# Moving filler products between three gaps of a recurrence, and one weight quad's preparation one tile later

## The edit

`filled` maps the 24 places of a head's recurrence to 16 shares: a chunk's first and second place get one sixteenth of the 44 steps each (2.75 on average, before 1.83), and its third place gets none. `early` of the last head keeps its places. In block 0 of either MLP, ScalarE's `hi_quad` of quad 1 moves from the second tile to the third, behind `hi_tile` of that tile's successor; on GpSimd `lo_quad(1)` follows it and `quad_sums(2)` comes after the tiles. In the other blocks nothing moves.

```diff
+def filled(place):
+    return 2 * (place // 3) + min(place % 3, 2)
...
                 hi_tile(layer, 4 * b + n + 1)
                 if b == 0 and n == 1:
                     hi_quad(layer, 0)
-                if n == 1:
+                if n == (1 if b else 2):
                     hi_quad(layer, 4 * b + 1)
...
                         quad_sums(0)
                         lo_quad(0)
                         quad_sums(1)
-                    if n == 1:
+                    if n == (1 if b else 2):
                         lo_quad(4 * b + 1)
-                        quad_sums(4 * b + 2)
+                        if b:
+                            quad_sums(4 * b + 2)
+                if b == 0:
+                    quad_sums(2)
                 for d in range(4 * b + 2, min(4 * b + 5, QUADS)):
                     lo_quad(d)
...
             left = 96 - start
 
             def fill(place):
-                dense(head, start + left * place // 24, start + left * (place + 1) // 24)
+                dense(head, start + left * filled(place) // 16, start + left * filled(place + 1) // 16)
                 if last:
                     early(early_done(place + 9), early_done(place + 10))
```

## The program it belongs to

```python
def sq_relu_mlp(h, w_up, w_down):
    u = jax.nn.relu(h @ w_up)
    return (u * u) @ w_down

# gated DeltaNet, for each head, chunk after chunk
def step(S, inp):
    u_c, w_c, qd_c, kd_c, a_c, dl_c = inp
    v_new = u_c - jnp.einsum('nhck,nhkv->nhcv', w_c, S)
    o_c = jnp.einsum('nhck,nhkv->nhcv', qd_c, S) + jnp.einsum('nhcj,nhjv->nhcv', a_c, v_new)
    S = S * dl_c[..., None, None] + jnp.einsum('nhck,nhcv->nhkv', kd_c, v_new)
    return S, o_c
```

## Baseline

| | |
|---|---|
| time, median of 3 runs | 2639.41 us (2639.4 to 2643.42) |
| profiled execution: its own time, its span | 2645.77 us, 2643.9 us |
| mean granted TensorE clock, share of full speed | 0.987 |
| TensorE (PE) busy | 2566.5 us, 97% |
| VectorE (DVE) busy | 1584.5 us, 60% |
| ScalarE (ACT) busy | 933.2 us, 35% |
| GpSimd (POOL) busy | 430.1 us, 16% |
| chain that ended last, share on PE / DVE | 83% / 9% |

### Its profile

One profiled execution on the slowest core, in us unless ns is written; L12 is line 12 of the kernel. 1 busy time (PEld: TensorE's weight loads), 2 busy tenths in 40 slices (PEclk: granted clock), 3 DMA queues, 4 the chain that ended last, 5 costly groups with the idle time before them and its releaser, 6 DMA issues.

```text
span 2643.9 us, 53268 instructions
## 1 busy us (share of the span) xinstructions
PE 2566.5 (97%) x22862; PEld 2439.6 (92%) x22862; DVE 1584.5 (60%) x3076; ACT 933.2 (35%) x1920; POOL 430.1 (16%) x380
## 2 busy tenths in 40 slices
PE   7999999998999989999999999999998999999998
PEld 7899999997699989999999998876898999999997
DVE  6777777777476356555654634657754565556545
ACT  5545444344142123322332413446522232222322
POOL 0000000000400232243321000003102332434200
PEclk9999999998899999999999999999999999999999
DMA  3111011134221111111112233326111111111111
GB/s 144 57 51 42 27 42 43 50 130 170 85 74 41 41 48 49 49 49 49 49 49 64 77 104 123 112 84 218 42 41 49 41 52 46 57 49 49 49 41 65
DMA packets 85474, 178.25 MB, mean 67 GB/s; under 512 B 21809, under 2 KB 49705, under 8 KB 84521
## 3 DMA queue, kind: packets, MB, share of 16 engines
q1 hardware_dynamic: 76233, 162.60, 19.2%
q10 hardware_dynamic: 9008, 12.26, 1.5%
HBM read 143.83 MB, written 36.24 MB: 68 GB/s over the span
## 4 chain that ended last, share of the span: by engine, by line
PE 83%; DVE 9%; ACT 3%; POOL 2%; issue 1%; DMA 1%; SPq 0%; ACTq 0%; DVEq 0%; POOLq 0%
PE psum L2897 8%; PE psum L2895 8%; PE psum L2896 8%; PE psum L2925 6%; PE psum L2924 6%; PE psum L2926 6%; PE psum L2465 5%; PE psum L2466 5%; PE psum L2467 5%; PE psum L2539 3%; PE psum L2540 3%; PE psum L2541 3%; PE psum L2740 2%; PE psum L2491 2%; PE psum L3014 1%; PE psum L3015 1%
## 5 line engine op out<-in xcount | busy, mean ns | idle before, releaser
L2925 PE MATMUL psum<-c_lo,d_hi 128*128 128x258 f32 x1344 | 380.0, 283 | 0.0
L2924 PE MATMUL psum<-c_hi,d_hi 128*128 128x258 f32 x1344 | 379.8, 283 | 0.0
L2926 PE MATMUL psum<-c_hi,d_lo 128*128 128x258 f32 x1344 | 379.7, 283 | 0.0
L1331 POOL TENSOR_TENSOR d_lo<-d_raw,d_hi 128x1024 fp32r<-128x1024 f32 x96 | 205.8, 2167 | 628.9 <-ACT d_hi L1092 628.9
L2539 PE MATMUL psum<-x_hi,w_hi 128*128 128x352 f32 (+1 forms) x768 | 272.1, 354 | 2.6 <-DVE pre L1497 2.6
L2895 PE MATMUL psum<-x_hi,t_hi 128*128 128x258 f32 x896 | 254.1, 284 | 8.1 <-DVE t_lo L2038 8.1
L2895 PE MATMUL psum<-x_hi_b,t_hi 128*128 128x258 f32 x896 | 254.0, 284 | 7.9 <-DVE t_lo L2038 7.9
L2897 PE MATMUL psum<-x_hi_b,t_lo 128*128 128x258 f32 x896 | 254.6, 284 | 0.0
L2897 PE MATMUL psum<-x_hi,t_lo 128*128 128x258 f32 x896 | 254.5, 284 | 0.0
L2924 PEld LDWEIGHTS psum<-c_hi,d_hi 128*128 128x128 f32 x1344 | 254.4, 189 | 0.0
L2926 PEld LDWEIGHTS psum<-c_hi,d_lo 128*128 128x128 f32 x1344 | 254.3, 189 | 0.0
(11 more groups left out here) (428 smaller groups left out, 6611.1 us busy)
## 6 DMA issues: line engine op xcount, KB each, us to landing
w_raw<-in_w SPq DMA_DIRECT2D x86, 512.0 KB, 3.7
t_raw<-in_w_up SPq DMA_DIRECT2D x56, 512.0 KB, 3.5
d_raw<-in_w_quad SPq DMA_DIRECT2D x48, 512.0 KB, 3.5
q_tile<-scratch_q SPq DMA_DIRECT2D x24, 256.0 KB, 3.2
scratch_att<-o_out ACTq DMA_DIRECT2D x32, 132.0 KB, 2.9
x<-in_x SPq DMA_DIRECT2D x8, 516.0 KB, 8.8
s_state<-in_s_rec_in SPq DMA_DIRECT2D x2, 2048.0 KB, 15.1
out_s_rec<-s_state SPq DMA_DIRECT2D x8, 512.0 KB, 2.6
```

Source lines behind the costliest of these rows:

```text
L1331: pool.tensor_tensor(d_lo[:, d % 3, part], d_raw[:, d % 3, part], f(d_hi[:, d % 2, part]), ALU.subtract).then_inc(sem("quad_ready"), L.add ...
L2924: mm(out, whi, uhi, start=p in (1, 5, 2) and kk == 0, stop=False, skip_group_check=True)
L2925: mm(out, whi, ulo, start=False, stop=False, skip_group_check=True)
L2926: done = mm(out, wlo, uhi, start=False, stop=kk == 1, skip_group_check=True)
```

## Expected

TensorE, busy 97% of the span, was taken to bound the kernel at both places of the change. The sum was 2639.4 + 24 (recurrence) - 16 (MLP) = 2647 us, slower by 0.3%, with a range of 2635 to 2654 us.

## Measured

Run time stayed within half a per cent, up by 0.4%.

| | before | after |
|---|---|---|
| time, median | 2639.41 us | 2650.83 us |
| profiled span | 2643.9 us | 2648.8 us |
| granted clock, mean | 0.987 | 0.992 |

The ratio of after to before is 1.004, with a 95% interval of 1.0026 to 1.0054: slower by 7 to 14 us.

What follows compares the result with a forecast made beforehand.

Steps and rivals of the forecast that it cites:

- The state's update lies open: Recurrence, emptied third place: TensorE waits some 0.49 us for the new state, 7 x 7 = 49 times, +24 us.
- Larger shares of filler in the first two places have little to win: Recurrence, first two places: more dense steps there gain little, since waits for the first vz sum to 1.5 us.
- The weight tile's low part comes in time when the second quad is prepared a tile later: MLP: TensorE's 8 us wait per layer for the low part goes, -16 us, a little less if VectorE is slowed.
- The strongest way to the other side: Recurrence: state's wait mostly hidden, 0.15 us instead of 0.49; 7 us against 16 gives 2630 us; faster by over 0.2%: 0.15.

## Looking back

### Why the prediction was right

**The outcome's main cause.** With its third place empty, every chunk of the first seven heads leaves TensorE 0.49 us with nothing to do until VectorE has written the state with which the next chunk begins (0.56 us at a head's end). Moving the filler alone took the kernel from 2642.3 to 2667.2 us; leaving a single dense step in that place, beside the rest of the change, took it to 2622.6 us. The MLP part of the change is a gain by itself: with it alone the kernel took 2623.8 us. The whole change is the sum of a loss of about 26 us and a gain of about 17 us.

**The state's update lies open: right, size 24 us foreseen, 26.3 us measured, with one place overlooked.** The prediction read 0.49 us a chunk from the timeline before the change, as the time from TensorE being free to the state's end and a handover of about 0.05 us, times 7 heads of 7 chunks. The distance from the state increment's weight load to the next instruction on TensorE grew from 0.49 to 0.98 us, 23.9 us over the 49 chunks. What was left out is the end of a head, which was taken to cost nothing because the last chunk has no successor: there the first transposes of the next head now start 1.04 us after the increment's weight load, where the next instruction had come after 0.48 us, 7 times 0.56 us or 3.9 us. Part of it came back: the four state products, from their first weight load to the next instruction, went from 0.49 to 0.44 us (2.4 us less in 49 chunks) and the dense steps took 0.4 us less together, while the product with the inverse went from 0.24 to 0.27 us (1.4 us more in 56 chunks). The sum is 26.4 us, and the stage grew from 507.9 to 534.2 us.

**Larger shares of filler in the first two places have little to win: right.** The wait for the first vz sum was 1.5 us before and after, and the other differences in the heads are the small ones just named.

**The weight tile's low part comes in time when the second quad is prepared a tile later: right, size -16 us foreseen, -16.9 us measured, and that near only by luck.** ScalarE had waited 6.61 us for GpSimd's sums of the second quad, and made the tile's high part only behind that quad and the squares after it, and TensorE stood 8.1 and 7.9 us for the low part. With the quad behind the tile these waits are gone. Two terms were not in the sum. The idle time had cost more than itself: after it TensorE ran 5.8 us at a granted clock of 0.53, between the chip's two levels of 1.2 and 2.4 GHz but mostly at the lower, 28 matmuls where 51 fit at full clock, so the tile took 14.0 us (932.2 to 946.2) in place of 11.5 (945.6 to 957.1). Against these 2.5 us stands the first block's down-projection, which took 42.6 us in place of 40.4; 1.5 of these 2.2 us more lie in the new wait for VectorE. In the first layer that makes 8.3 us of standing still (from start to start) and 2.5 us of slow matmuls less, and 2.2 us more: 8.6 us less, 574.5 to 565.9. The second layer went from 574.2 to 565.9 us. That the two missing terms nearly cancel is luck: nothing in the prediction weighed one against the other. The Trainium skill, page "TensorE: Matmul & The Clock Gate", section "What's actually happening", says that "the default state is throttled, and activity releases the throttle"; the trace agrees: the clock was 1.00 before the wait, 0.53 behind it and 1.00 again from 938.0. The waits of 0.49 us in the recurrence did not lower it: in all windows of 100 us from 100 to 600 it stayed at 1.00.

**What the prediction did not see is how close it was.** It allowed for a little less gain if VectorE were slowed. The low part of the tile was done at 945.26 and TensorE asked for it at 945.61, so 0.35 us were left. Much of what made it close is in VectorE's rows of the second tile, beside GpSimd's: the same operation takes 1.48 us while GpSimd forms the first quad's remainder, and 0.43 us later.

```profile
932.85 1.48 DVE L2086 TENSOR_TENSOR c_raw<-c_raw 128x258 f32<-128x258 f32 x1 [3.60 <-ACT c_raw L1101]
934.25 2.07 DVE L2087 TENSOR_TENSOR c_raw<-c_raw 128x258 f32<-128x258 f32 x1
...
941.08 0.43 DVE L2086 TENSOR_TENSOR c_raw<-c_raw 128x258 f32<-128x258 f32 x1 [0.70 <-ACT c_raw L1101]
941.43 0.42 DVE L2087 TENSOR_TENSOR c_raw<-c_raw 128x258 f32<-128x258 f32 x1
```
```profile
931.64 2.40 POOL L1335 TENSOR_TENSOR d_lo<-d_raw,d_hi 128x1024 fp32r<-128x1024 f32 x1 [1.17 <-ACT d_hi L1096]
...
934.00 2.03 POOL L1335 TENSOR_TENSOR d_lo<-d_raw,d_hi 128x768 fp32r<-128x768 f32 x1
```

VectorE's first operation ends at 934.33, 0.29 us after GpSimd's first (934.04), and its second at 936.32, 0.29 us after GpSimd's second (936.03), as if each had to wait until GpSimd was through. That the two engines get in each other's way is read from these rows; no run took GpSimd's work away to show it. The Trainium skill, "GPSIMD Engine Reference", section "1. Specifications", has GpSimd share its SBUF interfaces with VectorE, with contention where VectorE's instruction has two SBUF inputs, as these have; the rows agree, with 1.48 and 2.07 us beside GpSimd's work and 0.43 and 0.42 us without.

**The strongest way to the other side** was that the state's wait would mostly be hidden, at 0.15 us, because a change between places also costs TensorE something that one gap less saves. It was not: each of the 49 waits cost its whole 0.49 us, and what came back at the state products was 0.05 us a chunk, not the 0.34 us that this way needed.

### What to carry to other kernels

Filler behind a serial chain belongs in every place where the chain hands over to another engine, and the least that a place needs is the length of that handover, read from the issue of the link's own instruction to the issue of what depends on it: here 0.98 us less 0.49 us of the chain's own work, one step of three matmuls. A place left empty costs its whole handover in each round, however full the other places are. Where one engine in program order serves two chains, put the part that the bound engine asks for first ahead of the part that waits for a slower engine.

### What the runs showed of the hardware that was not expected

An idle time of 8 us cost TensorE 2.5 us more behind it, by the lower granted clock (0.53 in 5.8 us), while 49 gaps of 0.49 us left the clock at 1.00. VectorE's operations on 128 x 258 elements went from 0.43 and 0.42 us to 1.48 and 2.07 us while GpSimd worked on 128 x 1024 and 128 x 768, and each ended 0.29 us after the GpSimd instruction that ran beside it.
